# Two-part first loads and splits, merge by token tiles, cross attention by pairs of heads between weight pieces, and a last stage in two column parts

### What does this kernel compute?

```python
memn = rms_norm(mem, mem_norm_w)               # first block, at the start
...
h = rms_norm(x, attn_norm_w[layer]); u = h @ w_in[layer]
mkv = memn @ w_mem_kv[layer]
...
y_a = o_a.reshape(bsz, seq, GDN_WIDTH) @ w_branch_gdn[i]
y_b = o_b.reshape(bsz, seq, GLA_VAL_WIDTH) @ w_branch_gla[i]
merged = sigmoid(gate_a) * y_a + sigmoid(gate_b) * y_b
x = x + merged @ w_out[i]

h = rmsnorm(x, norm_xattn_g[i]); m = rmsnorm(mem, norm_mem_g[i])
q = h @ xattn_wq[i]; k = m @ xattn_wk[i]; v = m @ xattn_wv[i]     # 4 heads of 256
p = softmax(q k^T * 256 ** -0.5)
x = x + (p v) @ xattn_wo[i]

h = rmsnorm(x, norm_mlp_g[i])
x = x + square(relu(h @ mlp_w1[i])) @ mlp_w2[i]
return rmsnorm(x, norm_final_g)
```

### What was edited?

Start: the memory activations come in three parts, the first weight unit in two parts that are split one by one (its products wait for their own half), and `x` comes last, in two column halves; the squares for the norms move to later places. Merge: the second branch product ends as `ends` does, tile 0 first, and `merge` runs per token tile; the turned keys of cross attention move into this branch. Cross attention: turn of q, scores with softmax, turn of weights, and output are done for one pair of heads, each piece put between groups of weight units of the q and output projections. End: the last three k-tiles are done for tile 0, then for tile 1 column half by column half; squares are summed by half, the gain multiply comes ahead of the row factor, and DVE and ACT each scale and store one half.

Core of the diff (the new bodies of `xa_scores`, `xa_softmax`, `xa_weights` and `xa_out` hold the instructions of before, regrouped by pair of heads):

```diff
--- before.py
+++ after.py
...
     def product(self, u, x, kt, t, hi, lo, bank, start, stop, *keys):
         xh, xl = x[:, 0, kt, t * P:(t + 1) * P], x[:, 1, kt, t * P:(t + 1) * P]
-        self.wait_ge(*self.at("lo", u))
+        self.wait_ge(*(self.at("lo", u) if u else self.at("lo", 0, kt % 2)))
         self.do.matmul(bank, xh, hi, start=start, stop=False)
         self.do.matmul(bank, xh, lo, start=False, stop=False)
...
+    def first_half(self, i):
+        c = slice(i * 512, (i + 1) * 512)
+        self.wait_ge(*self.at(f"ld_first{i}", 0))
+        self.do.copy(self.k.spl[:, 0, 0, c], self.k.raw[:, 0, c]).then_inc(*self.up("hi", (0, i)))
+        self.n = 1
+
...
-    def finish_a(self, t):
-        for j in range(2):
-            self.wait_ge(*self.at("rx", "x", "end", t, j))
+    def finish_squares(self, t, j):
+        self.wait_ge(*self.at("rx", "x", "end", t, j))
         self.fresh(f"f{t}")
-        self.do.activation(self.s(f"f{t}"), self.k.X[:, t, :], ACT.Square,
-                           accum_out=self.small(f"fs{t}", 1)).then_inc(*self.up("sq", ("end", t)))
+        self.do.activation(self.s2(f"f{t}")[:, j, :], self.k.X[:, t, j * 512:(j + 1) * 512], ACT.Square,
+                           accum_out=self.small(f"fs{t}{j}", 1)).then_inc(*self.up("sq", ("end", t, j)))
+
+    def finish_out(self, t):
+        self.wait_ge(*self.at("rs", "end", t))
+        self.wait_ge(*self.at("rx", "h", "end", t, 1))
+        o = self.s2(f"f{t}")[:, 1, :]
+        self.do.mul(o, o, self.small(f"fr{t}", 1)).then_inc(*self.up("am", ("end", t)))
+        self.wait_ge(*self.at("am", "end", t))
+        self.do.dma_start(self.k.out[0, t * P:(t + 1) * P, 512:1024], o).then_inc(*self.up("ld_out1", (t,)))
...
-    def merge(self, i):
-        for t in range(2):
-            self.wait_ge(*self.at("mm", f"m{i}", t))
...
+    def merge(self, i, t):
+        self.wait_ge(*self.at("mm", f"m{i}", t))
...
-    def finish_x(self):
-        for t in range(2):
-            self.wait_ge(*self.at("mm", "mlp_out", t))
-            for j in range(2):
-                v = self.k.X[:, t, j * 512:(j + 1) * 512]
-                self.do.tensor_tensor(v, self.ps("mlp_out", t, j), v, ALU.add).then_inc(*self.up("rx", ("x", "end", t, j)))
-
-    def finish_a(self, t):
-        self.wait_ge(*self.at("sq", "end", t))
-        self.do.tensor_scalar(self.small(f"fm{t}", 1), self.small(f"fs{t}", 1), 1.0 / D, EPS, ALU.mult,
-                              ALU.add).then_inc(*self.up("ss", ("end", t)))
+    def finish_x(self, t, j, *done):
+        v = self.k.X[:, t, j * 512:(j + 1) * 512]
+        self.wait_ge(*self.at("mm", *done))
+        self.do.tensor_tensor(v, self.ps("mlp_out", t, j), v, ALU.add).then_inc(*self.up("rx", ("x", "end", t, j)))
+
+    def finish_factor(self, t):
+        a, b = (self.small(f"fs{t}{j}", 1) for j in range(2))
+        for j in range(2):
+            self.wait_ge(*self.at("sq", "end", t, j))
+        self.do.scalar_tensor_tensor(self.small(f"fm{t}", 1), a, D * EPS, b, ALU.add, ALU.add).then_inc(*self.up("ss", ("end", t)))
+        for j in range(2):
+            c = slice(j * 512, (j + 1) * 512)
+            self.wait_ge(*self.at("ld_g_final", 0))
+            self.do.scalar_tensor_tensor(self.s(f"f{t}")[:, c], self.k.X[:, t, c], D ** 0.5, self.s("g_final")[:, c],
+                                         ALU.mult, ALU.mult).then_inc(*self.up("rx", ("h", "end", t, j)))
+
+    def finish_out(self, t):
+        o = self.s2(f"f{t}")[:, 0, :]
         self.wait_ge(*self.at("rs", "end", t))
-        self.wait_ge(*self.at("ld_g_final", 0))
-        self.do.scalar_tensor_tensor(self.s(f"f{t}"), self.k.X[:, t, :], self.small(f"fr{t}", 1), self.s("g_final"),
-                                     ALU.mult, ALU.mult).then_inc(*self.up("rx", ("end", t)))
+        self.wait_ge(*self.at("rx", "h", "end", t, 0))
+        self.do.tensor_scalar(o, o, self.small(f"fr{t}", 1), None, ALU.mult).then_inc(*self.up("rx", ("end", t)))
...
     def load_first(self):
-        mem = self.k.W["mem"]
+        self.load_mem(0, slice(0, 256))
+        raw, src = self.k.raw[:, 0, :].rearrange("p (a b) -> p a b", a=2), self.k.units[0]
+        for i in range(2):
+            self.do.dma_start(raw[:, i, :], src[:, i, :]).then_inc(*self.up(f"ld_first{i}", (0,)))
+        self.load_mem(1, slice(256, 512))
+        self.fetch(1)
+        self.load_mem(2, slice(512, 1024))
+        self.fetch(2)
+        self.fetch(3)
+        x = self.k.W["x"].rearrange("b (t p) d -> p (b t) d", p=P)
         for j in range(2):
             c = slice(j * 512, (j + 1) * 512)
-            for t in range(2):
-                self.do.dma_start(self.s(f"mem{t}")[:, c], mem[0, t * P:(t + 1) * P, c]).then_inc(*self.up(f"ld_mem{j}", (0,)))
-            if not j:
-                self.fetch(0)
-        x = self.k.W["x"].rearrange("b (t p) d -> p (b t) d", p=P)
-        for u in range(1, NR):
-            if u == 3:
-                self.do.dma_start(self.k.X[:, :, :], x).then_inc(*self.up("ld_x", (0,)))
-            self.fetch(u)
+            self.do.dma_start(self.k.X[:, :, c], x[:, :, c]).then_inc(*self.up(f"ld_x{j}", (0,)))
...
+def opening(E, acc, w, xin, ready, pre=None, groups=(1,) * 5):
 
     n0 = 0
-    for g in (3, 1, 1):
+    for g in groups:
         E.rows(acc, w, range(n0, n0 + g), n0, 8, xin, 0, ready, True, True, acc, None if n0 else pre)
         n0 += g
         E.ahead(LAST if n0 == 5 else LA)
+        yield
+
+
+def residual(E, acc, w, xin, ready, n, pre=None):
+
+    run(opening(E, acc, w, xin, ready, pre, (3, 1, 1)))
     ends(E, acc, w, range(5, 8), 5, 8, xin, 0, ready, True, n)
 
 
-def ends(E, acc, w, kts, n0, nk, xin, off, ready, first, n):
-
-    g = len(kts)
+def ends(E, acc, w, kts, n0, nk, xin, off, ready, first, n, take=None):
+
+
+    g, own = len(kts), take is None
+    if own:
+        take = lambda t: E.prepare(n, t)
     E.rows_open(w, kts)
     E.rows_half(acc, 0, 0, g, n0, nk, xin, off, ready, first)
-    E.prepare(n, 0)
+    take(0)
     E.rows_half(acc, 1, 0, g - 1, n0, nk, xin, off, ready, first)
     E.need(n, 0, 0)
     E.need(n, 0, 1)
     E.rows_half(acc, 1, g - 1, g, n0, nk, xin, off, ready, first)
-    E.prepare(n, 1)
-    E.acc_done(acc, n)
+    take(1)
+    if own:
+        E.acc_done(acc, n)
...
-    mem = lambda E, t, j: (E.s(f"mem{t}"), f"ld_mem{j}")
+    mem = lambda E, t, p: (E.s(f"mem{t}"), (f"ld_memq{min(p, 2)}", 0))
+    xin = lambda E, t, p: (E.k.X[:, t, :], (f"ld_x{p // 2}", 0))
+    kv0 = lambda k: E.cols("kv0", at_col(W["w_mem_kv"][0], 0), k, 1, "ys", tiles("mem"))
+    E.first_half(0)
     E.turn_in("mem", mem, 0)
+    E.first_half(1)
     E.turn_in("mem", mem, 1)
+    E.take("kv0")
+    kv0(0)
+    E.ahead(1)
+    E.turn_in("mem", mem, 2)
     E.ahead(2)
-    E.take("kv0")
-    E.cols("kv0", at_col(W["w_mem_kv"][0], 0), 0, 1, "ys", tiles("mem"))
-    E.turn_in("mem", mem, 2)
     E.turn_in("mem", mem, 3)
+    kv0(1)
     E.ahead(2)
-    xin = lambda E, t, j: (E.k.X[:, t, :], "ld_x")
-    for k in range(3):
-        E.cols("kv0", at_col(W["w_mem_kv"][0], 0), k + 1, 1, "ys", tiles("mem"))
-        E.turn_in("attn0", xin, k)
-        E.ahead(2)
-        if k < 2:
-            E.squares_in("mem", mem, k, f"mem{k}")
-            E.give(f"mem{k}", ("sq", "mem", k))
-    E.evac("kv0", "mem")
+    for t in range(2):
+        E.squares_in("mem", mem, t, f"mem{t}")
+        E.give(f"mem{t}", ("sq", "mem", t))
+    kv0(2)
+    E.turn_in("attn0", xin, 0)
+    E.ahead(2)
+    kv0(3)
+    E.turn_in("attn0", xin, 1)
+    E.ahead(2)
+    E.turn_in("attn0", xin, 2)
     E.turn_in("attn0", xin, 3)
     E.ahead(3)
+    E.evac("kv0", "mem")
     E.take("rd0", "rd1", "rd2")
     E.load_tables()
     u = lambda l, i, pre=None: block(E, f"u{l}{i}", W["w_in"][l], 512 * i, "xs", f"attn{l}", pre)
     first = u(0, 0)
     next(first)
+    next(first)
     for t in range(2):
-        next(first)
         E.take(f"sqx{t}")
         E.squares_in("attn0", xin, t, f"sqx{t}")
         E.give(f"sqx{t}", ("sq", "attn0", t))
+    next(first)
     plan(chain(first, u(0, 1)), (mem_keys(E, 0), (1, 2, 3, 5)))
     E.take("O0", "O1")
     ret, ma, norm = retention(E), mem_attention(E, 0), out_norm(E, 0)
...
+    def kept_in():
+        for i, n in enumerate(("xk0", "xk1", "xv0", "xv1")):
+            E.take(n)
+            E.load_kept(i, n)
+        E.take("g_xattn")
+        E.load_gain("xattn")
+        yield
+
+    def kept_turn():
+        E.take("xkT0", "xkT1")
+        for i in range(2):
+            E.xa_turn("k", i, f"xk{i}", (f"ld_kv{i}", 0))
+            E.give(f"xk{i}", ("mx", "xt", "k", i, 1))
+            yield
+    plan(branch(E, "m0", W["w_branch_gdn"], "ys", turned("ya"), None, (1,) * 8), (og, (1,)), (kept_in(), (2,)),
+         (yb(), (3, 4, 5, 6)))
+    for t in range(2):
+        E.merge(0, t)
     E.let_merged(0)
-    run(branch(E, "m1", W["w_branch_gla"], "xs", turned("yb")))
-    E.merge(1)
```

(89 more changed lines are left out.)

### What does the profiler show before the change?

How to read it: one execution, slowest core, us unless ns; L and a number is a source line. 1 busy time by engine, 2 the same in 40 slices (tenths; PEclk the granted TensorE clock), 3 DMA queues, 4 the chain that set the end, 5 groups by cost and what they waited for, 6 DMA issues and landing times.

```text
span 1362.6 us, 16569 instructions
## 1 busy us (share of the span) xinstructions
PE 1331.6 (98%) x6640; PEld 1094.6 (80%) x6640; DVE 829.8 (61%) x1099; ACT 691.5 (51%) x1015; POOL 169.7 (12%) x135
## 2 busy tenths in 40 slices
PE   7999999999999999999999999999999899999997
PEld 5788888888878888888888897787668788888886
DVE  5657754657885665555689964577356564645453
ACT  5664543545776454444477543455344345544442
POOL 0110000000300010000006432242120000110100
PEclk9999999999999999999899999999999899999999
DMA  7755566754555576565445343223237352566561
GB/s 254 224 164 154 187 223 222 226 189 150 162 163 173 183 229 191 186 185 186 139 140 154 109 119 98 68 81 101 62 92 260 120 179 91 171 216 195 176 197 51
DMA packets 118412, 220.44 MB, mean 162 GB/s; under 512 B 8208, under 2 KB 53520, under 8 KB 118336
## 3 DMA queue, kind: packets, MB, share of 16 engines
q1 hardware_dynamic: 114736, 206.60, 48.1%
q0 software_dynamic: 2736, 10.53, 2.5%
q10 hardware_dynamic: 864, 2.26, 0.4%
HBM read 216.21 MB, written 3.15 MB: 161 GB/s over the span
## 4 chain that ended last, share of the span: by engine, by line
PE 90%; DVE 4%; ACT 2%; DMA 2%; issue 1%; POOL 0%; ACTq 0%; SPq 0%
PE ps L335 25%; PE ps L337 24%; PE ps L336 24%; PE ps L352 1%; PE ps L695 1%; DVE spl L1344 1%; PE ps L720 1%; PE ps L778 1%; ACT spl L944 1%; PE ps L555 1%; PE ps L715 1%; PE ps L870 1%; PE ps L777 1%; PE ps L911 1%; PE ps L680 1%
## 5 line engine op out<-in xcount | busy, mean ns | idle before, releaser
L1344 DVE TENSOR_TENSOR spl<-raw,spl 128x1024 fp32r<-128x1024 f32 x388 | 475.4, 1248 | 168.7 <-ACT spl L944 167.2
L944 ACT CAST spl<-raw 128x1024 fp32r<-128x1024 f32 x388 | 401.3, 1050 | 209.5 <-PE ps L337 114.9
L335 PE MATMUL ps<-spl,xs 128*128 128x512 f32 x1056 | 422.6, 400 | 0.0
L337 PE MATMUL ps<-spl,xs 128*128 128x512 f32 x1056 | 412.7, 391 | 0.0
L336 PE MATMUL ps<-spl,xs 128*128 128x512 f32 x1056 | 412.2, 390 | 0.0
L335 PEld LDWEIGHTS ps<-spl,xs 128*128 128x128 f32 x1056 | 199.0, 188 | 42.8 <-issue 4.2
L337 PEld LDWEIGHTS ps<-spl,xs 128*128 128x128 f32 x1056 | 198.8, 188 | 42.7
L336 PEld LDWEIGHTS ps<-spl,xs 128*128 128x128 f32 x1056 | 199.2, 189 | 39.2 <-issue 0.5
L335 PE MATMUL ps<-spl,ys 128*128 128x512 f32 x496 | 201.7, 407 | 7.1 <-DVE spl L1344 3.7
L337 PE MATMUL ps<-spl,ys 128*128 128x512 f32 x496 | 195.1, 393 | 0.0
L336 PE MATMUL ps<-spl,ys 128*128 128x512 f32 x496 | 194.5, 392 | 0.0
(11 more groups left out here) (295 smaller groups left out, 1216.2 us busy)
## 6 DMA issues: line engine op xcount, KB each, us to landing
raw<-in_w_in SPq DMA_DIRECT2D x112, 512.0 KB, 3.8
raw<-in_w_gate_up SPq DMA_DIRECT2D x176, 256.0 KB, 4.2
raw<-in_mlp_w SPq DMA_DIRECT2D x64, 512.0 KB, 4.2
raw<-in_w_down SPq DMA_DIRECT2D x44, 512.0 KB, 4.5
raw<-in_w_out SPq DMA_DIRECT2D x24, 512.0 KB, 3.6
raw<-in_w_mem_kv SPq DMA_DIRECT2D x8, 512.0 KB, 6.4
raw<-in_xattn_wk SPq DMA_DIRECT2D x8, 512.0 KB, 4.0
raw<-in_xattn_wv SPq DMA_DIRECT2D x8, 512.0 KB, 3.9
```

Of the source, the lines that this page charges most:

```text
L335: self.do.matmul(bank, xh, hi, start=start, stop=False)
L337: m = self.do.matmul(bank, xl, hi, start=False, stop=stop)
L944: self.do.copy(self.k.spl[:, u % NH, 0, :], self.k.raw[:, u % NR, :]).then_inc(*self.up("hi", (u,)))
L1344: self.do.tensor_tensor(lo, self.k.raw[:, u % NR, :], hi.bitcast(F32), ALU.subtract).then_inc(*self.up("lo", (u,)))
```

### How long did it take before?

| | before |
|---|---|
| median of 3 runs | 1361.69 us (1360.91 to 1362.3) |
| profiled execution, its own time | 1363.83 us |
| its span in the profile | 1362.6 us |
| TensorE (PE) busy | 1331.6 us, 98% |
| VectorE (DVE) busy | 829.8 us, 61% |
| ScalarE (ACT) busy | 691.5 us, 51% |
| GpSimd (POOL) busy | 169.7 us, 12% |
| granted TensorE clock, mean | 0.994 of full speed |
| chain of work that ended last, share on PE | 90% |
| DMA, mean over the span | 162 GB/s |

### Faster or slower?

| | changed |
|---|---|
| median of 4 runs | 1348.28 us (1346.0 to 1350.9) |
| median of 4 runs of the kernel before beside them | 1361.99 us (1360.91 to 1363.23) |
| ratio, 95% interval | 0.99 (0.9877 to 0.9922) |
| profiled execution, its own time and span | 1349.69 us, 1348.4 us |
| TensorE (PE) busy | 1329.1 us, 99% |

The kernel is 13.7 us, or 1.0%, faster. Busy time of the engines hardly moved: TensorE stood for 31.0 us of the span before and for 19.3 us now, and its busy time is 2.5 us shorter for the same 6640 instructions.

What follows compares the result with a forecast made beforehand. TensorE, busy 98% of its span, bounds the kernel, so only gaps and slow stretches give time back: 6.5 + 2.5 + 2 + 1.5 = 12.5 us off 1361.7, 1349.2; with about 1 us of new waits, 1350.0 us, between 1345 and 1356.

Steps and rivals of the forecast that it cites:

- Merge, forecast 6.5 us: 1068 to 1077 us and the 33 us behind: about 3.5 us of the 4.35 us gap and nearly all clock loss go.
- Cross attention, forecast 2.5 us: 1128 to 1150 us: softmax and copies run behind weight pieces, so about 2.5 of 3.2 us of waiting go.
- Start, forecast 2 us: First product, at 11.05 us: begins about 2 us earlier with half a weight unit and one pair less ahead.
- End, forecast 1.5 us: After the last matmul, some 8 us: one column half of tile 1 remains, steps in series, about 1.5 us less.
- New waits, forecast 1 us: Pieces woven into the projections need DVE and ACT, which also split weights; small waits may eat about 1 us.
- The way to the slow side, 1366 us: Wherever placed, pieces and smaller first loads delay weight splits; TensorE waits, clock drops: about 1366 us; slower by over 0.2%, 0.02.

### Why was the prediction right or wrong?

The measured 1348.28 us lies 1.7 us below the forecast of 1350.0 us, in a range of 1345 to 1356 us. The main cause of the 13.7 us is that TensorE, busy 98% of the time before, stands less: 19.3 us in place of 31.0. The largest part of it is the merge of the two branches, where it no longer waits for DVE nor runs slowly behind that wait: with the merge by token tiles alone in the kernel before, the kernel took 1356.41 us against 1362.29 us, 5.9 us less, and the stretch from the first branch product to the turn ahead of the q projections was 7.3 us shorter.

- **Merge, forecast 6.5 us.** Right, and a little small: 7.3 us in its stage. The gap of 4.35 us went nearly whole (0.15 us left), since tile 0 is merged under the products of tile 1, and with it 3 us of low clock. With the merge alone put back in the changed kernel the gap returned, 4.38 us of idle time, and behind it a clock of 0.59 over 4 us; the low clock cost 1.6 us this time, so its price is not fixed. With the sixteen transposes of the keys (1.9 us) set into the same gap, 2.8 us of waiting stayed and the clock was full, in one execution. The Trainium skill, "TensorE: Matmul & The Clock Gate", Part 1, says that the slow clock is the default and that activity of the engine lifts it. The trace with the merge put back agrees in that the low clock came behind idle time.
- **Cross attention, forecast 2.5 us.** Right against the kernel before: the stage lost 4.4 us, of which some 1.8 us are the turned keys that moved into the branch (the merge's stage took 66.8 us without them and 68.6 with them), so 2.6 us. But what this part is worth was not the same in the other runs. With the merge mended and cross attention not woven in, which two kernels had, the clock fell at its waits and 1.7 us were lost in each of the two traces, where the one trace of the kernel before had a full clock at almost the same waits. So the merge alone made the kernel 5.9 us faster by the medians, for a stage shorter by 7.3, and taking attention out from between the weights made the changed kernel's stage 3.6 us longer. Whether the mended merge is what brings the low clock there is not shown.
- **Start, forecast 2 us: the term that was mis-sized.** It gave 3.9 us. The first product came 2.2 us earlier (11.05 to 8.83 us), as forecast, but the sum stopped there: the waits behind it, 0.31 us for a split of weights and 0.49 us for the normed keys, and smaller ones went as well, and 3.65 us were won by 50 us into the span. The rest goes with a wait of 0.36 us at 490 us, and waits there came and went between executions whatever the start. With start and end put back, the way to the narrow products took 2.8 us more.
- **What holds the start.** The forecast named half a unit and one pair less on DVE. That removed DVE's wait of 3.4 us, but the first product was then held by the load of the second part of the memory activations, landing at 8.03 us. Part of what cleared the way was not in the forecast: the change writes a constant on ACT at once, and so the activation table is loaded at 1.73 us, while data are still on their way, and not at 5.84 us, when they had come. The first row is of the kernel before, the second of the changed one:

```profile
5.84 1.28 ACT L979 ACT_TABLE_LOAD   x1 [5.84 <-DMA vec<-in_vecs]
...
1.73 1.28 ACT L954 ACT_TABLE_LOAD   x1 [1.73 <-PEq L2917]
```

The Trainium skill, "ScalarE: Activation LUTs", "What ACT_TABLE_LOAD costs", measures about 1283 ns for such a load; both traces show 1.28 us. What this move is worth by itself was not run.
- **End, forecast 1.5 us.** It gave 2.0 us, 8.1 to 6.1 us. The chain was as described: add, square, factor, gain and scale in series. But the premise that only one column half of tile 1 remains after the last product did not come true: DVE added the first half at 1341.71 us, 0.6 us before that product's end, and the squares of both halves ran behind it, from 1342.43 us. The parts of the 2.0 us were not run one by one.
- **New waits, forecast 1 us.** Only one came, 0.94 us for the copy of the first q block. It lies in the cross attention stage, so the 2.6 us above have it taken off already, and no further term is due.
- **The way to the slow side, 1366 us**, asked for late splits at every place where pieces were put in. None shows: DVE's split is on no wait of TensorE in the trace after.

The terms that the traces show, 7.3 + 2.6 + 3.9 + 2.0 = 15.8 us, exceed the spans' difference of 14.2 us by 1.6 us. That is the low clock at the narrow products, which happened to last longer in the profiled execution after. So the mechanisms hold, but that the total came so near is in part luck: every term but the new waits was forecast too small, by 3.3 us together, and low clock outside the change hid some of it.

### What carries over to other kernels?

In a kernel that TensorE bounds, look for the few places where a sum must be complete before element-wise work of another engine can make the next operand, and let one part of the tokens finish ahead so that this work runs under the products of the rest. Price such a gap by the granted clock in the rows behind it as well as by its idle time, and look again at the other gaps once it is mended: in the two traces here with the merge mended and these waits left, a place that had been free of clock loss cost 1.7 us. An early move can be worth more than what shows at the first product, as here 2.2 us there and 3.65 us by 50 us: compare the place of an instruction far behind it. And where runs of one program scatter, compare stage by stage, and the clocks of all runs, ahead of the medians.

### What did the runs show of the hardware?

**A low clock without any wait.** Seven kernels were profiled: the one before, the changed one, and five variants. Each execution had a stretch at half clock that begins in, or right behind, a group of 48 products of 128x32 near 670 us, in a part that no version changes and where TensorE is busy throughout. In the kernel before and after:

```profile
674.00:680.00 6.00, 6.00 (x17) 4.90 (x18) 0.63 (x2) 1.15 (x3) 0.00 (x0) 0.51 0.59 197
```

```profile
668.00:678.00 10.00, 10.00 (x36) 8.79 (x36) 1.40 (x2) 2.26 (x5) 0.00 (x0) 0.51 0.56 195
```

Its cost differs from run to run: summed over stretches of 2 us, each times one less its clock, 3.4 us in the kernel before and in the changed kernel with start and end put back; 5.1 us in the changed kernel, in the kernel before with the merge alone changed, and in the changed kernel with attention taken out from between the weights; 1.7 us in the two changed kernels with the merge put back. Taken off, the stretch from the first of these products to the first product of the first branch is 354.6 to 354.8 us in all seven. So the profiled time after carries 1.7 us that the change has nothing to do with, and the runs of the changed kernel, at clocks of 0.998, 0.998, 0.996 and 0.995, took 1346.0, 1346.86, 1349.69 and 1350.9 us. The same program differs so by up to 4.9 us, more than the parts of this change other than the merge are worth. With the lost time taken off (the span times one less its mean clock, an estimate, as the clock is rounded) the four spans are 1342.1, 1342.9, 1342.5 and 1343.0 us: nearly all of that scatter is the clock.

**Not settled.** In the one profiled execution of the kernel before, cross attention's waits of 1.48, 1.43 and 0.26 us brought no low clock, while 1.24, 1.42 and 0.26 us with the merge changed alone, and 0.82, 1.43 and 0.26 us in the changed kernel with attention put back, did. What differs is that the clock of the kernel before had fallen and risen 50 us earlier, in the merge. Whether that or chance decides was not tried; there is one trace of each.

**Short waits close together.** No single wait in the merge was longer than 2.6 us. Waits of 1.15, 0.60 and 2.59 us (before) and of 1.15, 0.70 and 2.53 us (merge put back) had the low clock behind them; 0.29 and 2.52 us, with the transposes of the keys ahead, did not. That is one trace of each.

**In the end stage something is left.** The first column half of token tile 1 is complete at about 1340.3 us, as half of its 18 products, one every 0.23 us, have run since 1338.07. But DVE adds it at 1341.71, right ahead of the second half, because the two gain multiplies of tile 0 come first in DVE's order:

```profile
1340.51 1.29 DVE L1863 SCALAR_TENSOR_TENSOR ar<-X,ar 128x512 f32<-128x512 f32 x2
1341.71 1.32 DVE L1853 TENSOR_TENSOR X<-ps,X 128x512 f32<-128x512 f32 x2
```

The squares of both halves then run in a row after the last product (1342.31). What another order would give was not tried.
